# Turning the outputs of seven retention heads with VectorE and ScalarE instead of TensorE

**Profiler page.** One profiled execution on the slowest core, in us unless ns is written; L12 is line 12 of the kernel. 1 busy time (PEld: TensorE's weight loads), 2 busy tenths in 40 slices (PEclk: granted clock), 3 DMA queues, 4 the chain that ended last, 5 costly groups with the idle time before them and its releaser, 6 DMA issues.

```text
span 2172.1 us, 25610 instructions
## 1 busy us (share of the span) xinstructions
PE 2160.1 (99%) x9642; PEld 1793.4 (83%) x9642; DVE 1375.4 (63%) x1764; ACT 1072.1 (49%) x1358; POOL 169.3 (8%) x285
## 2 busy tenths in 40 slices
PE   9999999999999999999999999999999999999998
PEld 7888888888888888888888888888888888888887
DVE  5866777776576654646777888665555555554444
ACT  5745555554455444444645666354444444444443
POOL 0011101111000000000111101120000000000000
PEclk9999999999999999999999999999999999999999
DMA  8777667768755757678878756697777777776664
GB/s 302 219 232 228 207 183 226 221 201 258 226 159 156 231 185 220 206 237 267 253 262 259 223 184 198 211 275 215 212 215 228 212 212 216 224 237 193 194 192 154
DMA packets 231412, 474.13 MB, mean 218 GB/s; under 512 B 17032, under 2 KB 17296, under 8 KB 230416
## 3 DMA queue, kind: packets, MB, share of 16 engines
q1 hardware_dynamic: 212128, 409.00, 61.1%
q0 software_dynamic: 18736, 62.93, 9.6%
q10 hardware_dynamic: 448, 0.86, 0.1%
HBM read 442.31 MB, written 30.41 MB: 218 GB/s over the span
## 4 chain that ended last, share of the span: by engine, by line
PE 96%; DMA 1%; DVE 1%; ACT 0%; issue 0%; POOL 0%; SPq 0%; DVEq 0%; ACTq 0%
PE ps L1652 31%; PE ps L1648 31%; PE ps L1647 31%; PE ps L1560 1%; PE ps L1576 1%; DMA stage<-bounce 1%; DMA bounce<-tmp 0%; DMA raw<-in_w_mem_kv 0%; PE ps L1529 0%; DVE w_lo L958 0%; ACT w_hi L624 0%; PE ps L1683 0%; PE ps L1681 0%; PE ps L1682 0%; DVE tmp L1138 0%
## 5 line engine op out<-in xcount | busy, mean ns | idle before, releaser
L958 DVE TENSOR_TENSOR w_lo<-raw,w_hi 128x1024 fp32r<-128x1024 f32 (+1 forms) x776 | 932.4, 1210 | 707.2 <-ACT w_hi L624 705.1
L624 ACT ACTIVATE w_hi<-raw 128x1024 fp32r<-128x1024 f32 (+1 forms) x776 | 811.9, 1050 | 902.5 <-PE ps L1652 815.1
L1647 PE MATMUL ps<-w_hi,xT_hi 128*128 128x512 f32 x1088 | 427.3, 393 | 0.0
L1648 PE MATMUL ps<-w_hi,xT_lo 128*128 128x512 f32 x1088 | 424.2, 390 | 0.0
L1652 PE MATMUL ps<-w_lo,xT_hi 128*128 128x512 f32 x1088 | 291.1, 390 | 0.2 <-DVE w_lo L958 0.2
L1648 PE MATMUL ps<-w_hi,u2T_lo 128*128 128x512 f32 x704 | 274.4, 390 | 0.0
L1647 PE MATMUL ps<-w_hi,u2T_hi 128*128 128x512 f32 x704 | 274.2, 389 | 0.0
L1652 PEld LDWEIGHTS ps<-w_lo,xT_hi 128*128 128x128 f32 x1088 | 204.3, 188 | 43.1 <-DVE w_lo L958 0.7
L1648 PEld LDWEIGHTS ps<-w_hi,xT_lo 128*128 128x128 f32 x1088 | 204.5, 188 | 42.1
L1647 PEld LDWEIGHTS ps<-w_hi,xT_hi 128*128 128x128 f32 x1088 | 204.3, 188 | 42.2
L1652 PE MATMUL ps<-w_lo,u2T_hi 128*128 128x512 f32 x704 | 188.3, 390 | 0.0
(11 more groups left out here) (266 smaller groups left out, 2283.1 us busy)
## 6 DMA issues: line engine op xcount, KB each, us to landing
raw<-in_w_in SPq DMA_DIRECT2D x368, 512.0 KB, 4.5
raw<-in_w_ffn_gate SPq DMA_DIRECT2D x88, 512.0 KB, 4.2
raw<-in_w_ffn_up SPq DMA_DIRECT2D x88, 512.0 KB, 4.5
raw<-in_w_ffn_down SPq DMA_DIRECT2D x88, 512.0 KB, 4.8
raw<-in_w_out SPq DMA_DIRECT2D x64, 512.0 KB, 5.5
bounce<-tmp POOLq DMA_DIRECT2D x50, 512.0 KB, 3.3
stage<-bounce POOLq DMA_DIRECT2D x160, 128.0 KB, 5.1
raw<-in_w_mem_kv SPq DMA_DIRECT2D x32, 512.0 KB, 6.1
```

The costliest lines, as they stand in the source:

```text
L624: nc.scalar.activation(w_hi[:, s, 0:per], raw[:, s, 0:per], ACT.Copy).then_inc(hi_ready, 1)
L958: nc.vector.tensor_tensor(w_lo[:, s, 0:per], raw[:, s, 0:per], w_hi[:, s, 0:per].bitcast(F32), ALU.subtract)\
L1647: nc.tensor.matmul(acc, part(hi, k, t), w_hi[:, s, k], start=h == 0 and k == 0, stop=False)
L1648: nc.tensor.matmul(acc, part(lo, k, t), w_hi[:, s, k], start=False, stop=False)
```

**Timings so far.**

| what | before |
|---|---|
| time, median of 3 runs | 2172.87 us (2172.07 to 2173.11) |
| the profiled execution's own time | 2173.86 us |
| its span | 2172.1 us |
| TensorE (PE) busy | 2160.1 us, 99% |
| VectorE (DVE) busy | 1375.4 us, 63% |
| ScalarE (ACT) busy | 1072.1 us, 49% |
| chain of waits, TensorE's share | 96% |
| granted TensorE clock | 0.999 |

**Computes.**

```python
    scores = jnp.einsum('bnqhd,bnkhd->bhnqk', qc, kc) * decay[None, None]
    inner = jnp.einsum('bhnqk,bnkhe->bnqhe', scores, vc)
    ...
    cross = jnp.einsum('bnqhd,bnhde->bnqhe', qc * xi[:, :, None], R_prev)
    o = (inner + cross).reshape(B, S, H, Dh)

    mu = jnp.mean(o, axis=-1, keepdims=True)
    var = jnp.mean(jnp.square(o - mu), axis=-1, keepdims=True)
    on = ((o - mu) * lax.rsqrt(var + EPS)).reshape(B, S, D_RET) * gn_w.astype(f32)
    return (jax.nn.silu(g.astype(f32)) * on).astype(q.dtype)
        ...
        y = jnp.concatenate([y_lru, y_ret], axis=-1)
        h = h + jnp.einsum('bse,ed->bsd', y, w_out[l])
```

**Change tried.** For heads 0 to 6 the result of the norm is turned by one VectorE transpose of 32 x 32 blocks into `y_blocks`, and 16 ScalarE copies of 32 x 64 elements put the blocks in their places in `y_turned`; `ret_hi` and `ret_lo` then read `y_turned` in SBUF. Head 7 is transposed by TensorE as before. In the tiles ScalarE makes four copies after each of the first four splits of the next tile, and `ret_hi` and `ret_lo` come after the fifth and sixth split rather than the third. In the output projection ScalarE makes eight copies after each of two splits.

```diff
-        def ret_y_bank(n):
-            return 5 if n >= QUAD else 4 + n % 2
+        def ret_yT(n):
+            return bank(5, 0, S) if n == 7 else y_turned[:, :]
...
+            def ret_move(n, first, last):
+                if first == 0:
+                    act.wait_ge(r_turned, n + 1)
+                    if n:
+                        act.wait_ge(r_lo, n)
+                to = y_turned[:, :].rearrange("p (t s) -> p t s", t=NT)
+                blocks = y_blocks[:, :].rearrange("p (m t a) -> p m t a", m=4, t=NT)
+                for k in range(first, last):
+                    m, g = k // 4, k % 4
+                    ins = nc.scalar.activation(to[32 * m:32 * (m + 1), :, 32 * g:32 * (g + 1)], blocks[32 * g:32 * (g + 1), m], ACT.Copy)
+                if last == 16:
+                    ins.then_inc(r_yT, 1)
...
-                    if prev and "ret" in prev and h == 2:
+                    if prev and "ret" in prev and h < 4:
+                        ret_move(prev["ret"], 4 * h, 4 * h + 4)
+                    if prev and "ret" in prev and h == 4:
                         ret_hi(prev["ret"])
                     if h == pos(tile, 3):
                         post(prev, h + 1)
...
-            tail_hooks(tiles[:6], "act_hooks", {7: [lambda: ret_hi(4)], 10: [lambda: ret_hi(5)], 13: [lambda: ret_hi(6)], 14: [lambda: ret_hi(7)],
+            tail_hooks(tiles[:6], "act_hooks", {
+                6: [lambda: ret_move(4, 0, 8)], 7: [lambda: ret_move(4, 8, 16), lambda: ret_hi(4)],
+                9: [lambda: ret_move(5, 0, 8)], 10: [lambda: ret_move(5, 8, 16), lambda: ret_hi(5)],
+                12: [lambda: ret_move(6, 0, 8)], 13: [lambda: ret_move(6, 8, 16), lambda: ret_hi(6)], 14: [lambda: ret_hi(7)],
...
                   .then_inc(r_y, 1)
+                if n < 7:
+                    dve.wait_ge(r_y, n + 1)
+                    if n:
+                        dve.wait_ge(r_yT, n)
+                    nc.vector.transpose(y_blocks[:, :].rearrange("p (m t a) -> p m t a", m=4, t=NT),
+                                        y_tok[:, :, 0:HD].rearrange("p t (m a) -> p m t a", a=32)).then_inc(r_turned, 1)
...
-                    if prev and "ret" in prev and h == 2:
+                    if prev and "ret" in prev and h == 5:
                         ret_lo(prev["ret"])
...
-                7: [lambda: ret_decay(5), lambda: ret_lo(4)], 8: [lambda: ret_norm(5)],
-                10: [lambda: ret_decay(6), lambda: ret_lo(5)], 11: [lambda: ret_norm(6)],
+                7: [lambda: ret_decay(5)], 8: [lambda: ret_lo(4), lambda: ret_norm(5)],
+                10: [lambda: ret_decay(6)], 11: [lambda: ret_lo(5), lambda: ret_norm(6)],
...
-                    if "ret" in tile and h == 6:
-                        ret_y(tile["ret"])
...
-                3: [lambda: ret_y(4), lambda: ret_scores(5)], 4: [lambda: ret_values(5)],
-                6: [lambda: ret_y(5), lambda: ret_scores(6)], 7: [lambda: ret_values(6)],
-                9: [lambda: ret_y(6), lambda: ret_scores(7)], 10: [lambda: ret_values(7)], 12: [lambda: ret_y(7)],
+                3: [lambda: ret_scores(5)], 4: [lambda: ret_values(5)],
+                6: [lambda: ret_scores(6)], 7: [lambda: ret_values(6)],
+                9: [lambda: ret_scores(7)], 10: [lambda: ret_values(7)], 12: [lambda: ret_y(7)],
```

More of the change, by code:

```diff
@@ L176, in build @@
         turned = at("turned", [P, 576], F32, 172)
+        y_turned = at("y_turned", [P, S], F32, 182)
+        y_blocks = at("y_blocks", [P, S], F32, 183)
         consts = at("consts", [P, C_END], F32, 185)
@@ L253, in build @@
             sem(n) for n in ("u_score", "u_max", "u_exp", "u_turned", "u_moved", "u_placed", "u_out", "u_y", "u_hi", "u_lo"))
-        r_score, r_dec, r_out, r_var, r_rstd, r_y, r_yT, r_hi, r_lo = (
-            sem(n) for n in ("r_score", "r_dec", "r_out", "r_var", "r_rstd", "r_y", "r_yT", "r_hi", "r_lo"))
+        r_score, r_dec, r_out, r_var, r_rstd, r_y, r_turned, r_yT, r_hi, r_lo = (
+            sem(n) for n in ("r_score", "r_dec", "r_out", "r_var", "r_rstd", "r_y", "r_turned", "r_yT", "r_hi", "r_lo"))
         l_sq, l_arg, l_conv, l_gate, l_own, l_tanh, l_nt, l_sqrt, l_y, l_hi, l_lo = (
@@ L692, in unit_hi @@
                 nc.scalar.activation(yT_hi[:, kc:kc + n], y_tok[:, 0:n], ACT.Copy, scale=0.5).then_inc(u_hi, 1)
+            def ret_move(n, first, last):
[10 more added lines that the diff above has]
+                    ins.then_inc(r_yT, 1)
             def ret_hi(n):
                 act.wait_ge(r_yT, n + 1)
-                nc.scalar.activation(y2T_hi[:, 8 + n], bank(ret_y_bank(n), 0, S), ACT.Copy, scale=gn_half[:, n:n + 1]).then_inc(r_hi, 1)
+                nc.scalar.activation(y2T_hi[:, 8 + n], ret_yT(n), ACT.Copy, scale=gn_half[:, n:n + 1]).then_inc(r_hi, 1)
             def lru_square(n):
@@ L1081, in ret_norm @@
                   .then_inc(r_y, 1)
+                if n < 7:
[4 more added lines that the diff above has]
+                                        y_tok[:, :, 0:HD].rearrange("p t (m a) -> p m t a", a=32)).then_inc(r_turned, 1)
             def ret_lo(n):
                 dve.wait_ge(r_hi, n + 1)
-                nc.vector.scalar_tensor_tensor(y2T_lo[:, 8 + n], bank(ret_y_bank(n), 0, S), gn_half[:, n:n + 1],
+                nc.vector.scalar_tensor_tensor(y2T_lo[:, 8 + n], ret_yT(n), gn_half[:, n:n + 1],
                                                y2T_hi[:, 8 + n].bitcast(F32), ALU.mult, ALU.subtract).then_inc(r_lo, 1)
@@ L1479, in _ @@
                 3: [lambda: ret_decay(4)], 5: [lambda: ret_norm(4)],
-                7: [lambda: ret_decay(5), lambda: ret_lo(4)], 8: [lambda: ret_norm(5)],
-                10: [lambda: ret_decay(6), lambda: ret_lo(5)], 11: [lambda: ret_norm(6)],
-                13: [lambda: ret_decay(7), lambda: ret_lo(6)], 14: [lambda: ret_norm(7), lambda: ret_lo(7), lambda: dve.wait_ge(in_h2, 16 * NT * NG)],
+                7: [lambda: ret_decay(5)], 8: [lambda: ret_lo(4), lambda: ret_norm(5)],
+                10: [lambda: ret_decay(6)], 11: [lambda: ret_lo(5), lambda: ret_norm(6)],
+                13: [lambda: ret_decay(7)], 14: [lambda: ret_lo(6), lambda: ret_norm(7), lambda: ret_lo(7), lambda: dve.wait_ge(in_h2, 16 * NT * NG)],
                 15: [lambda: post(first_half, 1, turn=False)]})
@@ L1604, in ret_y @@
                 pe.wait_ge(r_y, n + 1)
[L1605 to L1611, removed]
+                pe.wait_ge(tx_free[0], w.n["j0"])
+                transposes(lambda t, c: y_tok[:, t, 0:HD], 5 * NW, 1).then_inc(r_yT, 1)
             def lru_gates(n, heads):
```

**Effect.** The edit cost 0.76% of the run time.

| what | before | after |
|---|---|---|
| time, median | 2172.88 us, 4 runs (2172.07 to 2173.11) | 2189.96 us, 4 runs (2187.93 to 2191.41) |
| the profiled execution's own time | 2173.86 us | 2187.93 us |
| its span | 2172.1 us | 2185.9 us |
| ScalarE (ACT) busy | 1072.1 us | 1099.9 us |
| VectorE (DVE) busy | 1375.4 us | 1378.3 us |

The ratio of the times is 1.0076, with a 95% interval of 1.0064 to 1.0088: 17 us slower, twice the 8 us that were forecast, and outside the range (2176.5 to 2184.0 us).

What follows compares the result with a forecast made beforehand. TensorE was taken to bound the kernel, busy 99% of the span. New waits near 9.8 us less 1.7 us for removed transposes made about 8 us slower: 2180.8 us, range 2176.5 to 2184.0 us.

Steps and rivals of the forecast that it cites:

- the removed transposes are worth about 1.7 us: On TensorE, a chunk without a head's two transposes takes 2.74 us, not 2.97; seven heads give back about 1.7 us.
- A copy lasts 0.26 us, the block transpose on VectorE 0.45 us: On ScalarE, sixteen 32 x 64 copies cost about 4.2 us a head; its wait for norm and block transpose about 0.45 us.
- The copies of head 3 stand ahead of the tanh of `gr`: In the output projection, they push the tanh and head 4's decay by about 2.8 us; TensorE waits about 2.6 us.
- The rounds of heads 5 to 7: In the output projection, each grows to about 12 us from 9.8, so TensorE waits 2.0 to 2.6 us at each.
- Beside heads 0 to 3 ScalarE has room, and the four slots hide the delay.: In the tiles of heads 0 to 3, the copies' delay stays hidden and makes no TensorE wait.

**Why the prediction missed the size.**

About 8 us were forecast. The main cause of the 17 us is the sixteen ScalarE copies that put each head's blocks in place, 4.2 us a head in ScalarE's program order. With one copy of 0.40 us in their place, and all waits and places kept, the kernel took 2171.4 us, 1.7 us less than the kernel before beside it (ratio 0.999, 0.9981 to 1.000).

- **TensorE bounds the kernel, and the removed transposes are worth about 1.7 us.** Right: with the single copy 1.64 us were won in the stretch of the eight heads (122.12 us against 123.76).
- **A copy lasts 0.26 us, the block transpose on VectorE 0.45 us.** Right: four copies take 1.05 us, the transpose 0.446 us. The Trainium skill, VectorE: DVE Perf Modes, section "The TRN2 errata — SBUF-src ops pay a fixed extra latency per instruction", gives ScalarE from SBUF to SBUF 224 cycles plus, without a perf mode, one for each element of a partition at 1.2 GHz; by that an estimate is 240 ns for 64 elements and 400 ns for 256. The trace nearly agrees, with a median of 254 ns for 32 x 64 and 400 ns for 128 x 256 in one go.
- **The copies of head 3 stand ahead of the tanh of `gr`, on which head 4's decay hangs, and TensorE waits 2.6 us at the products of head 4 with the values.** Right for head 3 by itself: with only heads 3 to 6 turned by VectorE and ScalarE the tanh started 14.75 us after head 3's values, 3.0 us later than before (2.8 were forecast), and TensorE waited 2.70 us.
- **The rounds of heads 5 to 7 (from one head's values to the next) grow to about 12 us from 9.8, by waits of 2.0 to 2.6 us each.** Nearly right in length: 11.36, 12.10 and 12.08 us. The waits were none, 2.31 and 0.64 us; in the first and the third round TensorE ran in part at its lower clock (granted 0.70 and 0.66 in the mean of 5 us). The products with the values started 0.06 us after the decay each time, so the other two engines set the pace, and a slower TensorE took the place of a wait.
- **"Beside heads 0 to 3 ScalarE has room, and the four slots hide the delay."** This is the step that failed; it put the cost there at nothing. It looked at ScalarE and at the four slots through which the weight chunks stream, but VectorE stands between. VectorE's convolution for the recurrence follows a split that waits for ScalarE's, and the rotary work, the recurrence and the norm follow in program order: from the convolution's last steps to the end of head 1's norm VectorE idled about 1.1 us in all, so it could not catch up. The norm of head 1 ended 7.42 us behind its values, where 5.46 were usual, and each late norm started the next copies later. With head 1 alone turned by VectorE and ScalarE the norm of head 2 made TensorE wait 2.04 us. With all seven, the recurrence's gate products, which need the convolution, waited 1.2 and 2.4 us, and head 4's wait was 5.17 us, where it was 2.70 us with heads 0 to 2 left to TensorE. By the distances from values to values, that is 1.49 and 2.81 us more than forecast from head 1 to 2 and from 2 to 3 (+1.22 and +2.54 us, where -0.27 each was due), and 2.75 us more from head 3 to 4 (+5.10 us, where 2.6 less 0.25 were due): 7.05 of the 7.2 us by which the stretch (+15.25 us) passed the sum of the forecast (9.8 less 1.7 us).

What stays open: the medians differ by 17.1 us and the stretch by 15.25. The profiled execution was the fastest of the four (2187.93 us, the slowest 2191.41), and no row shows what the others lost on top.

**What to carry to other kernels.**

Before work goes to an engine that is half idle, follow each later instruction of that engine, and of the engines that take its results, to the next deadline of the engine that bounds the kernel; the share of idle time says nothing of a backlog that is handed from one stage to the next. A step costed at nothing deserves the same walk, since here the wait that head 3's copies make by themselves was forecast to 0.1 us (2.6 for 2.70), and the handing on was left out. Moving a head's 256 x 128 result by sixteen ScalarE copies cost 4.2 us of ScalarE to save 0.24 us of TensorE.

**What was not expected of the hardware.**

After a wait TensorE's clock could fall to its lower level, 1.2 GHz: behind the 5.17 us wait ahead of head 4's values the granted clock was 0.70 of full speed in the mean of 5 us, behind the 2.31 us wait ahead of head 6's it was 0.66. Windows of the kernel after (stretch; busy us by engine; granted clock third from the end):

```profile
1365.00:1370.00 5.00, 3.16 (x11) 2.78 (x12) 4.93 (x10) 2.28 (x3) 0.00 (x0) 0.70 0.31 94
...
1390.00:1395.00 5.00, 4.71 (x17) 3.89 (x18) 2.68 (x9) 2.01 (x5) 0.30 (x1) 0.66 0.41 133
```

Waits of the same length did not always end alike. A wait of 2.36 us at the recurrence's gate products left matmuls of 0.39 us behind it with all seven heads changed, and of 0.63 us with heads 0 to 3 alone changed; why it fell in one and not in the other stays open. With heads 0 to 3 that slow chunk cost 1.6 us between the values of heads 2 and 3 (28.49 against 26.88 us), and all of it came back ahead of head 4 (18.74 against 20.35): TensorE was waiting for the other two engines there (3.58 against 5.17 us), so a slower TensorE only shortened its wait. The Trainium skill, TensorE: Matmul & The Clock Gate, section "HAM oscillation — how this bites in real kernels", tells that waits between bursts of matmuls can put the array back to the lower clock. The trace agrees after the wait of 5.17 us; after 2.36 us the lower clock came in one of the two kernels.
